# Expert tiles 1 to 3: gathers of two slots of 64 tokens, summed in halves of TensorE's columns

## The diff under test

In tiles 1 to 3 a gather no longer holds one slot of 128 tokens but two slots of the same 64 tokens: the lower 64 partitions one slot, the upper 64 the other. Consecutive gathers (g = 0, 1) alternate between the tile's first and second 64 tokens. The scores of the routing are laid out for this by matmuls with 64 columns of stationary data. `pair_h` and `take_pair` make, for each half tile, a copy of its 64 tokens on both halves of the partitions. The matrix of weights becomes two stacked 64x64 diagonals (128x64), so each matmul fills 64 of TensorE's columns and adds the two slots in one go. `sum_pair` waits for two gathers and issues four matmuls of 512 columns, which alternate between the two halves of the columns; both buffers are released there. Tile 0 is as before. The number of gathers, their bytes, and the number of matmuls of the sum are as before.

```diff
+PAIR_FIRST, PAIR_EACH, PAIR_ROUND, PAIR_LAST = 100, 6, 12, 123
...
+        at_masks, _ = C_AT["low_near"]
+        diag_pair = const_sb[:, at_masks:at_masks + ROUND * HEAD].rearrange("p (b n) -> p b n", b=ROUND)
+        in_diag = h2[:, 0:2].rearrange("p k t -> p (k t)")
+        paired = {1: (uv_second[:, 0], uv_second[:, 1]), 2: (in_diag, rest[:, 0]), 3: (in_diag, rest[:, 1])}
...
+        def tokens(half):
+            return slice(half * HEAD, (half + 1) * HEAD)
+
+        def gathered(ap):
+
+            return ap.rearrange("p (m r g) -> p m g r", r=TOPK, g=2)
...
             def score(t):
-                for j in range(2 * PH):
-                    mm = nc.tensor.matmul(scores[:, j], qT[:, j, tile(t)], kT[:, j], start=True, stop=True)
+                for m in range(PH // 2):
+                    for g in range(2):
+                        of = slice(t * P + g * HEAD, t * P + (g + 1) * HEAD)
+                        for p in range(2):
+                            for j in range(2):
+                                n = 2 * (j * PH // 2 + m) + p
+                                mm = nc.tensor.matmul(scores[tokens(j), 2 * (2 * m + g) + p], qT[:, n, of], kT[:, n], start=True, stop=True)
                 mm.then_inc(scored, 1)
+
+            def pair_h(t, g):
+                for half in range(2):
+                    for j in range(2):
+                        mm = nc.tensor.matmul(scores[tokens(j), 4 * half:4 * half + 4].rearrange("p a n -> p (a n)"),
+                                              consts("ident")[:, tokens(g)], h_tok[:, t, half * T:(half + 1) * T], start=True, stop=True)
+                mm.then_inc(pair_summed, 1)
...
             def sum_rounds(t, first, end):
                 with pe.Fori(first, end) as r:
-                    for b in range(GROUPS):
-                        pe.wait_ge(diagonals, r * GROUPS + (t * SLOTS + b + 1))
+                    for b in range(0, GROUPS, 2):
+                        pe.wait_ge(diagonals, r * GROUPS + (t * SLOTS + b + 2))
                         pe.wait_ge(uv_in[b], (r + (t * ROUNDS + 1)) * 16)
-                        for half in range(2):
-                            mm = nc.tensor.matmul(total[:, t % 2, half], diag[:, b], v[b][:, half * T:(half + 1) * T],
-                                                  start=False, stop=False)
-                        mm.then_inc(used, 1)
+                        pe.wait_ge(uv_in[b + 1], (r + (t * ROUNDS + 1)) * 16)
+                        sum_pair(t, b)
+
+            def sum_pair(t, b):
+                for half in range(2):
+                    for g in range(2):
+                        mm = nc.tensor.matmul(total[tokens(g), t % 2, half], diag_pair[:, b + g], v[b + g][:, half * T:(half + 1) * T],
+                                              start=False, stop=False)
+                        if half:
+                            mm.then_inc(used, 1)
+
+            def sum_slots(t, at):
+                b = at % GROUPS
+                pe.wait_ge(diagonals, t * SLOTS + at + 2)
+                for g in range(2):
+                    pe.wait_ge(uv_in[b + g], (t * ROUNDS + at // GROUPS + 1) * 16)
+                sum_pair(t, b)
...
+                if at == PAIR_FIRST:
+                    pe.wait_ge(copied, 1)
+                    pair_h(1, 0)
+                if at == PAIR_FIRST + PAIR_EACH:
+                    pe.wait_ge(pair_made, 1)
+                    pair_h(1, 1)
...
-                    pe.wait_ge(copied, 1)
+                    pe.wait_ge(pair_made, 2)
...
-                    sum_rounds(t, SCORE_LAST + 1, ROUNDS)
+                    sum_rounds(t, SCORE_LAST + 1, PAIR_ROUND + 1)
+                    pe.wait_ge(copied, 3)
+                    pair_h(2, 0)
+                    sum_rounds(t, PAIR_ROUND + 1, PAIR_ROUND + 2)
+                    pe.wait_ge(pair_made, 3)
+                    pair_h(2, 1)
+                    sum_rounds(t, PAIR_ROUND + 2, ROUNDS)
                 else:
                     for at in range(SLOTS):
-                        sum_slot(t, at)
+                        if at % 2 == 0:
+                            sum_slots(t, at)
                         if at == TICK_TURN:
-                            if t == 2:
-                                pe.wait_ge(copied, 3)
+                            pe.wait_ge(pair_made, 2 * t)
                             turn_back(t - 1)
                         if at == TICK_SUM:
                             sum_back(t - 1)
@@ -2349,9 +2399,15 @@
                             sum_next(1)
                         if t == 3 and at == LATE_NEXT["sum"]:
                             sum_next(2)
+                        if t == 2 and at == PAIR_LAST:
+                            pe.wait_ge(f_rooted, 2)
+                            pair_h(3, 0)
                         if unit := UNIT_AT.get((t - 2) * SLOTS + at):
                             ffn_unit(*unit)
                 add_zero(t, start=False, stop=True).then_inc(tile_done, 1)
+                if t == 2:
+                    pe.wait_ge(pair_made, 5)
+                    pair_h(3, 1)
...
+            def take_pair(t, g):
+                act.wait_ge(pair_summed, 2 * (t - 1) + g + 1)
+                for half in range(2):
+                    ins = nc.scalar.copy(paired[t][g][:, half * T:(half + 1) * T],
+                                         scores[:, 4 * half:4 * half + 4].rearrange("p a n -> p (a n)"))
+                ins.then_inc(pair_made, 1)
...
-                nc.scalar.activation(diag[:, b], consts("ident"), ACT.Copy, scale=scale_[:, col]).then_inc(diagonals, 1)
+                whole, eye = (diag_pair, consts("eye")) if t else (diag, consts("ident"))
+                nc.scalar.activation(whole[:, b], eye, ACT.Copy, scale=scale_[:, col]).then_inc(diagonals, 1)
...
+                if at == PAIR_FIRST + 2:
+                    act.wait_ge(used, GROUPS + LAST_IN["second"] + 1)
+                    take_pair(1, 0)
+                if at == PAIR_FIRST + PAIR_EACH + 2:
+                    take_pair(1, 1)
...
-            gelu(1, SCORE_LAST + 1, ROUNDS - 1 - SCORE_LAST)
+            gelu(1, SCORE_LAST + 1, PAIR_ROUND + 1 - SCORE_LAST)
+            act.wait_ge(used, GROUPS + SLOTS)
+            take_pair(2, 0)
+            gelu(1, PAIR_ROUND + 2, 1)
+            take_pair(2, 1)
+            gelu(1, PAIR_ROUND + 3, ROUNDS - 3 - PAIR_ROUND)
             store(1)
             for t in range(2, TT):
                 for at in range(SLOTS):
@@ -2535,6 +2609,9 @@
                         high_unit(*unit)
                     if pair := SILU_AT.get((t - 2) * SLOTS + at):
                         silu_ffn(*pair)
+                if t == 2:
+                    take_pair(3, 0)
+                    take_pair(3, 1)
...
+                    else:
+                        a.tensor_copy(gathered(idx[:, t, slots]), flat[:, slots].rearrange("p (m g r) -> p m g r", g=2, r=TOPK))
+                        step(a.tensor_tensor(gathered(gate[:, t, slots]), e[:, heads].rearrange("p (m g) r -> p m g r", g=2),
+                                             bcast(rsum[:, heads].rearrange("p (m g) -> p m g", g=2), 3, TOPK), ALU.mult))
...
+                if t and at < 2:
+                    dve.wait_ge(pair_made, 2 * (t - 1) + at + 1)
+                a.tensor_tensor_reduce(out=rows, in0=rows, in1=paired[t][at % 2] if t else h_tok[:, 0], scale=1.0, scalar=0.0,
...
+            dve.wait_ge(pair_made, 2)
```

More of the change, by code:

```diff
@@ L1953, with experts @@
 TAKEN_LATE = [n for n in range(N_BLOCKS) if (n,) not in TAKE_AT.values()]
-def experts(nc, w, x, weight, keys, consts, uv_tab, norm_after, ffn_in, ffn_out, ffn_weight, next_w, kept):
+def experts(nc, w, x, weight, keys, const_sb, consts, uv_tab, norm_after, ffn_in, ffn_out, ffn_weight, next_w, kept):
     with ExitStack() as ctx:
@@ L1995, in experts @@
         a_first = [sb(f"ffn_half_a_{n}", 2, HALF, dt=F32R) for n in ("hi", "lo")]
-        sb("h_tok_rest", 2, D)
+        rest = sb("h_tok_rest", 2, D)
         h2 = sb("h2", KD, T)
@@ L2050, in experts @@
             "tile_summed", "tile_stored", "zero_ready", "pace_pool"))
+        pair_summed, pair_made = signal("h_pair_summed"), signal("h_pair_made")
         back_turned, back_added, back_squared, back_summed, back_rooted, back_scaled = map(signal, (
@@ L2400, in gelu @@
                         act.wait_ge(weights, g + 1)
-                        nc.scalar.activation(diag[:, b], consts("ident"), ACT.Copy, scale=scale_[:, at]).then_inc(diagonals, 1)
+                        nc.scalar.activation(diag_pair[:, b], consts("eye"), ACT.Copy, scale=scale_[:, at]).then_inc(diagonals, 1)
             def gelu_slot(t, at):
@@ L2652, in route @@
                                                 in1=pick[:, 1, heads].rearrange("p a b -> p (a b)"), op0=ALU.mult, op1=ALU.add))
-                    a.tensor_copy(idx[:, t, slots], flat[:, slots])
-                    step(a.tensor_tensor(gate[:, t, slots].rearrange("p (h k) -> p h k", k=TOPK), e[:, heads],
```

(17 more changed lines are left out.)

## The program it belongs to

```python
def block_fn(xb):                      # xb: the normed tokens
    q = (xb @ wq).reshape(T, PEER_HEADS, 2, PEER_KHALF)
    s = jnp.einsum('thpc,hpnc->thpn', q, keys)
    v1, i1 = lax.top_k(s[:, :, 0], PEER_TOPK)      # PEER_TOPK = 16
    v2, i2 = lax.top_k(s[:, :, 1], PEER_TOPK)
    ...                                            # top 16 of the 256 sums: sc, idx
    gate = jax.nn.softmax(sc, axis=-1)
    ug = jnp.take(u_tab, idx, axis=0)
    act = gelu(jnp.einsum('td,thkd->thk', xb, ug))
    vg = jnp.take(v_tab, idx, axis=0)
    return jnp.einsum('thk,thkd->td', gate * act, vg)
```

## Baseline

| what | value |
|---|---|
| time, median of 3 runs | 2915.38 us (2914.87 to 2918.26) |
| span of the profiled execution | 2913.8 us |
| TensorE matmul busy (PE) | 2644.0 us, 91% |
| VectorE busy (DVE) | 1881.3 us, 65% |
| ScalarE busy (ACT) | 1248.5 us, 43% |
| GpSimd busy (POOL) | 762.7 us, 26% |
| bytes moved by DMA | 714.85 MB, mean 245 GB/s |
| of it by the gathers (software queue) | 536.90 MB |

### Its profile

The page is one execution under the profiler, slowest core; times in us unless marked ns, Lnnn a source line. Parts: engine busy times, 40 slices in busy tenths (PEclk is TensorE's granted clock), DMA queues, the critical chain, the costliest instruction groups (busy, mean ns, idle before and its releaser), DMA issues. The chain is left out here.

```text
span 2913.8 us, 44027 instructions
## 1 busy us (share of the span) xinstructions
PE 2644.0 (91%) x16052; PEld 1801.7 (62%) x16052; DVE 1881.3 (65%) x3780; ACT 1248.5 (43%) x2748; POOL 762.7 (26%) x684
## 2 busy tenths in 40 slices
PE   8979999998787888889899899999999999999998
PEld 6669865453333333445555555699866777788876
DVE  7966668768967757976666665576666734555522
ACT  5622244444434343555556553444435455322221
POOL 0223214444444545444444444100000000000000
PEclk9989999999999989999999999999999999999999
DMA  4220128999999999999999999756421211323231
GB/s 159 69 71 22 40 95 314 394 340 422 416 379 420 422 405 422 417 410 419 420 419 418 419 420 420 271 188 181 151 71 56 66 58 62 102 94 94 85 134 49
DMA packets 128591, 714.85 MB, mean 245 GB/s; under 512 B 14232, under 2 KB 17176, under 8 KB 61720
## 3 DMA queue, kind: packets, MB, share of 16 engines
q0 software_dynamic: 73728, 536.90, 45.0%
q1 hardware_dynamic: 53528, 173.37, 17.6%
q10 hardware_dynamic: 1152, 2.10, 0.2%
HBM read 707.07 MB, written 7.86 MB: 245 GB/s over the span
## 5 line engine op out<-in xcount | busy, mean ns | idle before, releaser
L2245 PE MATMUL expert_total<-uv_rows,h 128*128 128x512 f32 x960 | 459.8, 614 | 71.6 <-ACT h L2411 71.0
L2159 POOL DMA_INDIRECT uv_rows<-in_peer_uv,expert_ids x288 | 340.6, 1183 | 418.2 <-PE expert_total L2245 248.3
L2672 DVE CUSTOM_DVE_ANT_0 uv_rows<-uv_rows,h_tok 128x1024 f32<-128x1024 f32 x240 | 291.6, 1224 | 162.7 <-DMA uv_rows<-in_peer_uv,expert_ids 160.0
L2245 PEld LDWEIGHTS expert_total<-uv_rows,h 128*128 128x128 f32 x960 | 174.6, 194 | 315.8 <-ACT h L2411 159.8
L2407 ACT ACTIVATE expert_acts<-expert_dots 128x1 f32<-128x1 f32 x384 | 77.6, 202 | 495.3 <-DVE expert_dots L2672 494.7
L2222 PE MATMUL expert_total<-uv_rows,h 128*128 128x512 f32 x384 | 190.4, 644 | 41.2 <-ACT h L2401 41.2
L2691 DVE TENSOR_TENSOR ffn_half_w_lo<-uv_rows,ffn_half_w_hi 128x1024 fp32r<-128x1024 f32 (+1 forms) x136 | 162.0, 1192 | 81.8 <-ACT ffn_half_w_hi L2431 78.6
L2431 ACT CAST ffn_half_w_hi<-uv_rows 128x1024 fp32r<-128x1024 f32 (+1 forms) x136 | 137.8, 1014 | 113.6 <-PE score_out L2276 63.3
L2222 PEld LDWEIGHTS expert_total<-uv_rows,h 128*128 128x128 f32 x384 | 76.8, 207 | 151.9 <-issue 123.6
L2274 PE MATMUL score_out<-ffn_half_x_hi,ffn_half_w_hi 128*128 128x256 f32 x528 | 167.7, 318 | 0.0
L2664 DVE CUSTOM_DVE_ANT_0 uv_rows<-uv_rows,h_tok 128x1024 f32<-128x1024 f32 x96 | 116.4, 1226 | 73.6 <-DMA uv_rows<-in_peer_uv,expert_ids 73.0
(11 more groups left out here) (581 smaller groups left out, 6493.8 us busy)
## 6 DMA issues: line engine op xcount, KB each, us to landing
uv_rows<-in_ffn_w_in SPq DMA_DIRECT2D x88, 512.0 KB, 6.0
ffn_in_w<-in_ffn_w_in SPq DMA_DIRECT2D x43, 512.0 KB, 3.5
mix_w<-in_w_in SPq DMA_DIRECT2D x39, 512.0 KB, 3.5
uv_rows<-in_ffn_w_out SPq DMA_DIRECT2D x32, 512.0 KB, 4.1
last_w<-in_ffn_w_out SPq DMA_DIRECT2D x7, 1408.0 KB, 6.2
w_in<-in_w_in SPq DMA_DIRECT2D x19, 512.0 KB, 3.5
wq_w<-in_peer_wq SPq DMA_DIRECT2D x15, 512.0 KB, 4.8
uv_rows<-in_ffn_w_out SPq DMA_DIRECT2D x16, 384.0 KB, 3.5
```

The costliest lines, as they stand in the source:

```text
L2159: nc.gpsimd.indirect_dma_start(out=uv[first + j].rearrange("p a d -> p (a d)"), out_offset=None, in_=uv_tab, in_offset=bass.IndirectOffset ...
L2245: mm = nc.tensor.matmul(total[:, t % 2, half], diag[:, b], rows_of(t, at)[:, 1, half * T:(half + 1) * T], start=False, stop=False)
L2672: a.tensor_tensor_reduce(out=rows, in0=rows, in1=h_tok[:, t], scale=1.0, scalar=0.0, op0=ALU.mult, op1=ALU.add, accum_out=dot[:, b:b + 1]) ...
```

## Timing with the edit

Run time went up by 1.3%.

The changed kernel takes 2953.02 us (median of 4 runs, 2948.16 to 2955.6) against 2915.12 us before: slower, by a ratio of 1.0127 (95% interval 1.0113 to 1.0142). The span of the profiled execution is 2946.3 us, 32.5 us more than before.

The account below looks back on a forecast made before the run. The prediction took the gathers' traffic to bound tiles 1 to 3. Gains of at most 5.5 us plus 1 to 2 us and a loss of 0 to 3 us were to cancel within 0.2%, giving 2914 us, range 2902 to 2924 us.

Parts of the forecast that it names:

- The gathers' traffic is the bound in tiles 1 to 3: From 860 to 1850 us: DMA always busy at 417 to 418 GB/s; at most 5.5 us to win, plus 1 to 2.
- The halves work at the same time, a pair takes 2 us in place of 4: Sums of tiles 1 to 3: both column halves overlap, so two slots take about 2 us of TensorE time.
- the 380 us forecast for all of tiles 1 to 3: TensorE time removed from the sums: some 190 pairs x 2 us, almost none of it on the path.
- The FFN units stay at their fixed slots, so no work moves: Next FFN's units in the gather stretch: no work moves there from behind the last tile; no time counted.
- A buffer is held 2.5 us longer: Gather buffers in tiles 1 to 3: each is held until its partner has landed too, 2.5 us longer.
- the start of tile 3 costs about 11 us: Second half's tokens are ready only behind tile 2's last sum; dot, weights, pair, closing sum, pair_h, copies: about 11 us.
- the queue, in which a gather takes 14.3 us to land, covers most of it: 0 to 3 us: Gathers queued in tiles 1 to 3 hide most of the holding and tile 3's start; 0 to 3 us loss.
- The way to a slower kernel: Tiles 2 and 3: no overlap, 64-column matmuls stay at 1 us, plus switching; about 2935 us; slower by over 0.2%: 0.18.
- The price of switching: TensorE changing between the sum's 64-column and the FFN's 128-column matmuls: 1 us per unit and 0.1 us per slot.
- The rival's own prices: Slower case in tiles 2 and 3: 1 us per unit, 0.1 us per slot, only 9% of TensorE idle; about 2935 us.

## Looking back

### Why the prediction was wrong

The kernel became 38 us slower (2953.0 for 2915.1 us; 2914 was forecast, 2924 at most). The main cause is the order of work on TensorE: the sum now waits for two slots, and a unit of the next FFN that stands at an even slot (29 of the 60 units in tiles 2 and 3) comes behind a pair and so behind a slot that had not been ahead of it. VectorE still asks for the unit's product two slots behind the unit, before it makes the second of the two dots that TensorE's next pair needs. The two engines wait for each other in turn, buffers are released late, and the queue of gathers runs low. With nothing changed but the unit ahead of the pair the kernel takes 2921.5 us; so 31.6 of the 38 us hung on that, and without them the time would have been inside the range. From the other end, with VectorE taking the product one slot later and TensorE's program untouched, it takes 2931.0 us. With every slot summed and released by itself it takes 2915.4 us, and nothing of the loss is left.

Point by point:

- *The gathers' traffic is the bound in tiles 1 to 3, so TensorE's freed time wins next to nothing.* Right. With sums slot by slot, tile 3's tokens made early and the unit's product taken one slot later, the changed kernel moves 417 and 419 GB/s in the stretches from 860 to 1200 and to 1850 us and takes 2914.1 us, a ratio of 0.9996 (0.9987 to 1.0005).
- *The halves work at the same time, a pair takes 2 us in place of 4.* Right: 1.94 us, against 1.98 us for a single slot before. The Trainium skill, "TensorEngine Tiling (Array Packing)", section Theoretical Speedup, gives up to twice where a small dimension is at most 64; this trace agrees, with 1.94 us for two slots where two times 1.98 us were needed. From 860 to 1850 us TensorE was busy 225 us less, for the 380 us forecast for all of tiles 1 to 3. The pairs took 2.5 us on average (450.3 us of busy time for about 178 pairs), in part because the granted clock was lower: one took 3.59 us where it was 0.72. The saving was real but off the path.
- *The FFN units stay at their fixed slots, so no work moves.* This is the step that failed: the delay of the units, and what waits for them, stood in the sum at nothing. They keep their slot numbers, but not their place in TensorE's order relative to VectorE's: the prediction looked for moved work and did not ask who waits for the unit. VectorE's waits for the product rose from 29.7 to 135.8 us between 1200 and 1850 us. The wait for a second slot is a new dependency; the forecast counted it for the buffers alone.
- *A buffer is held 2.5 us longer, the start of tile 3 costs about 11 us, and the queue, in which a gather takes 14.3 us to land, covers most of it: 0 to 3 us.* Too small: the holding alone costs 7 us. Slot-by-slot sums with paired release took 2922.5 us, with single release 2915.4 us. The chain at tile 3's start was sized about right (VectorE stood 9.2 us in the changed kernel, 7.6 us with slot-by-slot sums), and with a full queue it costs nothing in the median: 2915.4 us with it. In the changed kernel, where a gather landed after 11.6 us, making the tokens early wins 12.5 us; beside the mended order it wins nothing (2920.7 for 2921.5 us). The cover was counted with the queue of the kernel before, and the change itself drained it.
- *The way to a slower kernel was that the halves would not overlap, with 1 us lost at each unit for switching between matmuls of 64 and 128 columns, about 2935 us.* They overlap, and the slower time came by another way. The price of switching came from no row. In the changed kernel a unit's first matmul starts 0.52 us behind the last of the sum's, where the sum's own matmuls follow each other at 0.43 us, and on the way back it is 0.21 us for 0.12 before: by that some 0.1 us each way, an estimate. The slot-by-slot kernel switches as often and takes 2915.4 us. The rival's own prices (60 units, 256 slots at 0.1 us, less the 55.5 us in which TensorE stood idle from 1200 to 1850 us) also add up to nearer 2945 than 2935 us.

The lower clock is not the main cause. With the unit ahead of the pair the granted clock from 1200 to 1850 us was 0.86, lower than the 0.89 of the changed kernel, and the kernel took 2921.5 us; with zero matmuls in TensorE's idle time it was 0.98 and the kernel took 2952.2 us. Whether the clock has a small share in the loss stays open, since the zero matmuls can cost time of their own.

The halved sum did probably pay inside the pairs. The kernel before takes 3039.2 us when its sums of 128 columns wait for two slots, the changed one 2953.0; with the unit ahead of the pair in both it is 2940.8 and 2921.5 us. These kernels differ in layout and copies as well, so the gain is not shown to be that of the halves alone. Against the kernel before there was nothing to win: the bound lay elsewhere.

### What to carry to other kernels

When a wait is widened from one item to two, list what stands behind it in that engine's order and who waits for that, not only which buffers are held; place the interleaved work ahead of the widened wait, or let its consumer come later. A queue that hides latencies is a stock that all of them draw on: size each against the queue as the change leaves it. And freed time on an engine that is not the bound bought nothing here, so every dependency that came with it was pure loss.

### What the runs showed of the hardware

- Two float32 matmuls of 64 stationary columns on different halves ran side by side: start times 0.01 us apart (1299.67 and 1299.68 us in the changed kernel), 0.59 us each, with the next two 0.43 us behind them.
- Loading 64 columns of float32 weights took 137 ns (median, sums of the changed kernel), 128 columns 190 ns (sums of the kernel before).
- Changing between matmuls of 64 and 128 columns cost some 0.1 us each way, an estimate from the starts of neighbouring matmuls (0.52 us for 0.43, 0.21 us for 0.12).
- With the unit ahead of the pair the granted clock was 0.79 from 860 to 1200 us and 0.86 from 1200 to 1850 us, for 0.93 and 0.99 before, and the time was 2921.5 us, 0.25% longer. A pair of slots took 1.94 us, or 3.59 us in a stretch with a granted clock of 0.72, a mean between its two levels (1.2 and 2.4 GHz).
- Where sums went slot by slot, in the order left, left, right, right with a wait ahead of each slot, TensorE's busy time from 860 to 1200 us fell from 275.5 to 250.5 us; with pairs, in the order left, right, left, right without a wait between, it was 193.2 us. Which of the two, order or wait, keeps the halves from overlapping was not tested.
- The gathers, 8 KB for each of 128 partitions, ran at 417 to 419 GB/s over 990 us in the kernel before, with the DMA engines busy all the time (share 1.01); a faster TensorE did not raise that.
